# Column sums of three modulation parts moved in a transformer block with adaptive norms and expert lookup

**Trace summary.** How to read it: one execution, slowest core, us unless ns; L and a number is a source line. 1 busy time by engine, 2 the same in 40 slices (tenths; PEclk the granted TensorE clock), 3 DMA queues, 4 the chain that set the end, 5 groups by cost and what they waited for, 6 DMA issues and landing times.

```text
span 2088.6 us, 34199 instructions
## 1 busy us (share of the span) xinstructions
PE 1905.2 (91%) x10307; PEld 1630.8 (78%) x10307; DVE 1509.2 (72%) x2117; ACT 950.2 (45%) x1497; POOL 680.4 (33%) x411
## 2 busy tenths in 40 slices
PE   0489979799999999999999996689999999999997
PEld 0479758699888888888888885578887888888886
DVE  6898579763788889998876769977765555455555
ACT  1043333443444444445544448854444444444443
POOL 1000020000788888889964448710000000000000
PEclk9789959899999999999999999999999999999999
DMA  9979469991566666666677762048776666666554
GB/s 391 414 304 382 177 247 374 272 241 38 141 191 188 190 189 189 190 181 181 182 191 187 185 156 86 0 151 295 277 251 183 202 204 210 232 206 200 193 191 151
DMA packets 229618, 439.09 MB, mean 210 GB/s; under 512 B 23538, under 2 KB 158144, under 8 KB 216000
## 3 DMA queue, kind: packets, MB, share of 16 engines
q1 hardware_dynamic: 225648, 416.31, 63.0%
q0 software_dynamic: 3888, 22.14, 3.1%
q10 hardware_dynamic: 32, 0.01, 0.0%
HBM read 434.12 MB, written 4.21 MB: 210 GB/s over the span
## 4 chain that ended last, share of the span: by engine, by line
PE 74%; DVE 11%; DMA 5%; issue 4%; ACT 2%; POOL 1%; SPq 1%; DVEq 1%; ACTq 0%; POOLq 0%
PE ps L887 21%; PE ps L889 11%; PE ps L937 9%; PE ps L938 9%; PE ps L940 9%; DMA raw<-in_peer_v_dram 4%; PE ps L658 4%; PE ps L660 4%; PE ps L659 4%; DVE acc L1341 3%; PE ps L653 2%; DVE hotB L1764 2%; DVE hotB L1760 1%; DVE eL L1801 1%; POOL eL L545 1%
## 5 line engine op out<-in xcount | busy, mean ns | idle before, releaser
L887 PE MATMUL ps<-h,eH 128*128 128x512 f32 x2048 | 718.3, 395 | 6.2 <-POOL eL L545 6.1
L545 POOL TENSOR_TENSOR eL<-raw,eH 128x1024 fp32r<-128x1024 f32 x224 | 552.7, 2474 | 284.4 <-ACT eH L1195 282.7
L889 PE MATMUL ps<-h,eL 128*128 128x256 f32 x2048 | 574.6, 281 | 0.0
L1801 DVE TENSOR_TENSOR eL<-raw,eH 128x1024 fp32r<-128x1024 f32 x256 | 312.9, 1224 | 298.9 <-ACT eH L1288 298.9
L887 PEld LDWEIGHTS ps<-h,eH 128*128 128x128 f32 x2048 | 384.5, 188 | 97.6 <-POOL eL L545 8.8
L1288 ACT CAST eH<-raw 128x1024 fp32r<-128x1024 f32 x256 | 269.8, 1054 | 388.8 <-PE ps L940 315.6
L1195 ACT CAST eH<-raw 128x1024 fp32r<-128x1024 f32 x256 | 269.4, 1052 | 363.0 <-PE ps L889 298.1
L937 PE MATMUL ps<-eH,aH 128*128 128x512 f32 x1024 | 399.5, 390 | 7.1 <-DVE eL L1801 7.1
L938 PE MATMUL ps<-eL,aH 128*128 128x512 f32 x1024 | 399.1, 390 | 0.0
L1718 DVE STREAM_TRANSPOSE raw<-raw 128x1024 f32<-128x1024 f32 x256 | 317.1, 1242 | 104.1 <-DMA raw<-in_peer_u_dram 97.0
L889 PEld LDWEIGHTS ps<-h,eL 128*128 128x128 f32 x2048 | 387.7, 189 | 0.0
(11 more groups left out here) (266 smaller groups left out, 2427.2 us busy)
## 6 DMA issues: line engine op xcount, KB each, us to landing
raw<-in_peer_u_dram SPq DMA_DIRECT2D x1024, 128.0 KB, 2.9
raw<-in_peer_v_dram SPq DMA_DIRECT2D x256, 512.0 KB, 4.0
ring<-in_ada_w_dram SPq DMA_DIRECT2D x40, 2048.0 KB, 18.0
ring<-in_w_out_dram SPq DMA_DIRECT2D x8, 2048.0 KB, 12.5
ring<-in_peer_wq_dram SPq DMA_DIRECT2D x32, 512.0 KB, 17.5
piece<-in_ada_w_dram POOLq DMA_DIRECT2D x13, 1024.0 KB, 6.0
ring<-in_w_in_dram SPq DMA_DIRECT2D x6, 2048.0 KB, 15.0
ring<-in_w_uq_dram SPq DMA_DIRECT2D x2, 1536.0 KB, 9.2
```

The source lines that it names most:

```text
L545: pool.tensor_tensor(by_k(eL[:, j % RING, :]), turned(raw[:, j % RAW, :]), by_k(eH[:, j % RING, :].bitcast(F32)), ALU.subtract).then_inc(u ...
L887: pe.matmul(ps[:, bank, :], eH[:, slot, k * P:(k + 1) * P], h2[:, kk].rearrange("p a t -> p (a t)"), start=kk == 0, stop=False, skip_group ...
L889: mm = pe.matmul(ps[:, bank, 0:T], eL[:, slot, k * P:(k + 1) * P], h2H[:, kk, :], start=False, stop=kk == KT - 1, skip_group_check=True)
L1801: dve.tensor_tensor(eL[:, slot, :], raw[:, slot, :], eH[:, slot, :].bitcast(F32), ALU.subtract).then_inc(v_lo, 1)
```

**Starting point.**

- median of 3 runs: 2088.74 us (2082.75 to 2096.38)
- the profiled execution's own time: 2090.75 us
- its span: 2088.6 us
- TensorE matmul busy: 1905.2 us (91%)
- VectorE busy: 1509.2 us (72%)
- ScalarE busy: 950.2 us (45%)
- query heads (first L653 stage) begin: 203.37 us
- first turned probabilities (L775): 256.62 us
- output projection: 306.1 to 402.2 us
- transposes of the residual (L647) begin: 417.35 us
- first matmul of the experts' query projection: 426.74 us
- granted TensorE clock: 190 to 252.2 us, 252.2 to 256.7, 256.7 to 309.4: 1.00, 0.79, 0.50

**Reference program.**

```python
c_act = jax.nn.silu(c)
mod = c_act @ ada_w[l] + ada_b[l]
shift1, scale1, gate1, shift2, scale2, gate2 = jnp.split(mod, 6, axis=-1)
h = modulate(rms_norm(x, pre_mix_g[l]), shift1, scale1)
proj = h @ w_in[l]
...
y_pool = multiscale_pool(proj[..., :o1], pool_w[l], pool_scale[l])
y_mla = mla_attention(proj[..., o1:o2], proj[..., o2:o3], proj[..., o3:], cos, sin,
                      q_norm_g[l], w_uq[l], kv_norm_g[l], w_ukv[l])
y = jnp.concatenate([y_pool, y_mla], axis=-1) @ w_out[l]
x = x + gate1[:, None, :] * rms_norm(y, post_mix_g[l])
h = modulate(rms_norm(x, pre_ffn_g[l]), shift2, scale2)
y = peer_ffn(h, peer_wq[l], peer_sub_keys[l], peer_u[l], peer_v[l])
x = x + gate2[:, None, :] * rms_norm(y, post_ffn_g[l])
```

**Change tried.**

1. TensorE's column sums of gate1 (part 2) no longer run as a block ahead of the first turned probabilities: two of them follow each of the eight query heads (`gate_columns`).
2. VectorE does eight ada steps between the third pooling group and the rotation of the queries; in attention the steps of each head go from 4, 4, 2, 2, 2, 2, 2, 3, 3 to 2, 2, 2, 1, 2, 1, 2, 2, 2.
3. The column sums of shift2 (part 3) move from the middle of the output projection to behind it, next to those of scale2 (part 4), which now use another PSUM bank. VectorE reads both sums after it has written the residual x1, not before.
4. ScalarE does a square root of two constants ahead of the last sums of squares.
5. The low part of the first expert-query weight pair moves to where that of the second pair was, and that of the second pair moves into the loop behind the residual's transposes.

```diff
--- before.py
+++ after.py
@@ -619,7 +619,7 @@
 
             def ada_columns(i, bank):
 
-                pe.wait_ge(mod_read, i)
+                pe.wait_ge(mod_read, min(i, 3))
                 for h in range(2):
                     pe.wait_ge(ada_op, i * STEPS + STEPS - 1 + h)
                     sums = acc[(2 * i + h) % 4]
@@ -634,6 +634,17 @@
                             col = i * KT + h * 8 + j
                             mm = pe.matmul(ps[:, bank, col:col + 1], sums[:, j * P:(j + 1) * P], ones[:, 0:1],
                                            start=True, stop=True, skip_group_check=True)
+                    mm.then_inc(acc_used, 1)
+
+            def gate_columns(h):
+                if h == 0:
+                    pe.wait_ge(mod_read, 2)
+                if h % 4 == 0:
+                    pe.wait_ge(ada_op, 2 * STEPS + STEPS - 1 + h // 4)
+                for c in (2 * h, 2 * h + 1):
+                    mm = pe.matmul(ps[:, 1, 2 * KT + c:2 * KT + c + 1], acc[c // 8][:, c % 8 * P:(c % 8 + 1) * P], ones[:, 0:1],
+                                   start=True, stop=True, skip_group_check=True)
+                if h % 4 == 3:
                     mm.then_inc(acc_used, 1)
 
             def gate_rows(m, bank):
@@ -714,6 +725,7 @@
                     pe.wait_ge(cT_out, (4, 4, 4, 6)[h // 2])
                 mm_group(ps[:, KV_BANK[h // 2], (h % 2) * T:(h % 2 + 1) * T], lambda k: wuq[k // 2][:, k % 2, h, 0:NOPE],
                          lambda k: cT[:, k, :], 4).then_inc(qn_mm, 1)
+                gate_columns(h)
             pe.wait_ge(u_out, 8)
             for tt in range(TT):
                 mm_group(ps[:, 4 + tt, :], lambda k: cT[:, k, tt * P:(tt + 1) * P],
@@ -795,7 +807,6 @@
                     pe.wait_ge(pool_out, 2 * m + 2)
                     mm_group(ps[:, KV_BANK[m], :], lambda k: cT[:, 4 + k, tt * P:(tt + 1) * P],
                              lambda k: wkv[:, k, 4 * hh:4 * hh + 4, NOPE:2 * NOPE], 2).then_inc(v_mm, 1)
-            ada_columns(2, 1)
             pe.wait_ge(v_out, 4)
             for h in range(HEADS):
                 turn_probs(h)
@@ -823,9 +834,8 @@
                                     catL[:, k, tt * P:(tt + 1) * P], wh, wl, k == 0, k == KT - 1)
                     if k % 2:
                         mm.then_inc(w_used, 1)
-                if n == 1:
-                    ada_columns(3, 0)
-            ada_columns(4, 0)
+            ada_columns(3, 0)
+            ada_columns(4, 1)
 
 
             pe.wait_ge(diag2, 2)
@@ -1141,6 +1151,7 @@
                         gate_out(0, 1)
                     if n and j == 2:
                         y_squares(n - 1)
+            act.activation(stat[:, 60:62], ones[:, 0:2], ACT.Sqrt)
             y_squares(3)
             act.wait_ge(y_rc, 1)
             act.activation(stat[:, 38:40], stat[:, 36:38], ACT.Sqrt).then_inc(y_rs, 1)
@@ -1365,15 +1376,15 @@
                 seq(dve.tensor_tensor(gcol[:, m, :], gcol[:, m, :], vcols[:, post:post + KT], ALU.mult))
                 dve.nop().then_inc(gcol_ready, 1)
 
-            def scale_column(dst, i, bias, g):
-
-                seq(dve.scalar_tensor_tensor(dst, part_sums(i, 0), 1.0, vcols[:, bias:bias + KT], ALU.add, ALU.add))
+            def scale_column(dst, i, bank, bias, g):
+
+                seq(dve.scalar_tensor_tensor(dst, part_sums(i, bank), 1.0, vcols[:, bias:bias + KT], ALU.add, ALU.add))
                 dve.nop().then_inc(mod_read, 1)
                 seq(dve.tensor_tensor(dst, dst, vcols[:, g:g + KT], ALU.mult))
 
-            def shift_column(dst, i, bias):
-
-                seq(dve.tensor_tensor(dst, part_sums(i, 0), vcols[:, bias:bias + KT], ALU.add))
+            def shift_column(dst, i, bank, bias):
+
+                seq(dve.tensor_tensor(dst, part_sums(i, bank), vcols[:, bias:bias + KT], ALU.add))
                 dve.nop().then_inc(mod_read, 1)
 
             dve.wait_ge(silu_done, 1)
@@ -1412,9 +1423,9 @@
                 seq(dve.tensor_scalar(diag[:, tt, :], ident, stat[:, 4 + tt:5 + tt], None, ALU.mult))
                 dve.nop().then_inc(diag1, 1)
             ada(20)
-            scale_column(mod1[:, 0, :], 0, V_B1, V_G1)
+            scale_column(mod1[:, 0, :], 0, 0, V_B1, V_G1)
             ada(24)
-            shift_column(mod1[:, 1, :], 1, V_B0)
+            shift_column(mod1[:, 1, :], 1, 0, V_B0)
 
             dve.wait_ge(xn_out, KT)
 
@@ -1507,6 +1518,7 @@
                 seq(dve.tensor_copy(kp[:, 1:2, :], kp[:, 0:1, :]))
             dve.nop().then_inc(k_roped, 1)
             pool_group(2, WINDOWS[2])
+            ada(8)
             dve.wait_ge(qpe_mm, 2)
             for tt in range(TT):
                 rotate(qrope[:, tt, :].rearrange("p (h f) -> p h f", h=HEADS),
@@ -1545,7 +1557,7 @@
                 if h == 4:
                     gate_column(0, 2, 1, V_B2, V_PO1)
                 if h <= HEADS:
-                    ada(4 if h < 2 else 3 if h > 6 else 2)
+                    ada(1 if h in (3, 5) else 2)
 
             def gated_y(n):
                 for tt in range(TT):
@@ -1561,9 +1573,6 @@
                         dve.wait_ge(g1_in, 16)
                     if n and j == 4:
                         gated_y(n - 1)
-                    if n == 3 and j == 5:
-                        shift_column(mod2[:, 1, :], 3, V_B3)
-                        dve.nop().then_inc(mod2_ready, 1)
 
             dve.wait_ge(y_sq, 8)
             for tt in range(TT):
@@ -1571,8 +1580,6 @@
             inverse_mean(stat[:, 36:38], stat[:, 36:38], D)
             dve.nop().then_inc(y_rc, 1)
             gated_y(3)
-            scale_column(mod2[:, 0, :], 4, V_B4, V_G2)
-            dve.nop().then_inc(mod2_ready, 1)
             dve.wait_ge(y_out, 8)
             dve.wait_ge(y_rs, 1)
             for tt in range(TT):
@@ -1582,13 +1589,16 @@
                     dve.scalar_tensor_tensor(
                         x1q[:, tt, :].rearrange("p (k q l) -> p q k l", q=4, l=QUAD)[:, q], yv[:, q],
                         stat[:, 38 + tt:39 + tt], xv[:, q], ALU.mult, ALU.add).then_inc(x1_done, 1)
-            weight_low("wq", 0, 0)
+            shift_column(mod2[:, 1, :], 3, 0, V_B3)
+            dve.nop().then_inc(mod2_ready, 1)
+            scale_column(mod2[:, 0, :], 4, 1, V_B4, V_G2)
+            dve.nop().then_inc(mod2_ready, 1)
             dve.wait_ge(x1_sq, 1)
             for tt in range(TT):
                 seq(dve.tensor_reduce(stat[:, 40 + tt:41 + tt], stat[:, 52 + 4 * tt:56 + 4 * tt], AX_X, ALU.add))
             inverse_mean(stat[:, 42:44], stat[:, 40:42], D)
             dve.nop().then_inc(x1_rs, 1)
-            weight_low("wq", 0, 1)
+            weight_low("wq", 0, 0)
             dve.wait_ge(x1_rs, 2)
             for tt in range(TT):
                 seq(dve.tensor_scalar(diag[:, tt, :], ident, stat[:, 44 + tt:45 + tt], None, ALU.mult))
@@ -1603,7 +1613,7 @@
                 both = slice(2 * j, 2 * j + 2)
                 dve.tensor_tensor(h2L[:, both, :], h2T[:, both, :], h2H[:, both, :].bitcast(F32),
                                   ALU.subtract).then_inc(h2L_out, 1)
-                if j in (2, 4, 6):
+                if j in (0, 2, 4, 6):
                     weight_low("wq", 0, 1 + j // 2)
 
             for n in range(4):
```

**Predicted.** TensorE was taken to set the pace up to the experts' query projection, except in attention, where VectorE's steps share the chain. The terms -3 - 5.4 - 1.8 = -10 us gave 2079 us, range 2069 to 2089.

**After the run.** The kernel needs nearly the same time, 0.46% less.

| | before | after |
|---|---|---|
| median of 20 runs each | 2091.85 us (2082.75 to 2099.65) | 2080.54 us (2075.44 to 2090.93) |
| ratio | | 0.9954, 95% interval 0.9941 to 0.9968 |
| span of the profiled execution | 2088.6 us | 2081.9 us |

What follows compares the result with a forecast made beforehand.

Steps and rivals of the forecast that it cites:

- Shift columns out of the projection: Middle of output projection: 3.84 us of columns leave, matmuls behind finish about 1.6 us sooner at full clock, -5.4 us.
- Gate columns between the query heads: Ahead of the first turned probabilities: block goes, same matmuls return between TensorE-bound query heads, about +4.4 and -4.4, zero together.
- The danger named: Query heads: one-column matmuls pull the clock low, about 14 us of heads take 28, giving about 2093 us.
- Ada steps moved: Attention: two VectorE steps in each of the last two rounds, late load less likely, -3 us; earlier removed steps matter little.
- Attention's clock: If the clock also stays at its high level into attention, up to 8 us more come off; outside the sum.
- The end behind the projection: Behind output projection: residual no longer waits for columns, -1.8 us; some 9 us of columns run beside it and hide.
- The earlier square root: ScalarE's earlier square-root load was taken to be off the path, with no term in the sum.

Runs made afterwards that it cites:

- only the end part of the change: Kernel before with only shift columns behind the output projection, both sums read behind the residual, early square root, moved low parts: ratio 0.9985.

**Why the prediction was right in its sum and wrong at the end of the projection.**

**The outcome.** The change made the kernel about 9.6 us faster (ratio 0.9954, 0.9941 to 0.9968; medians 2091.85 and 2080.54 us). The main cause is two stages that got shorter by about 6 us each: the output projection, because the column sums of the second shift part no longer stand in its middle, and attention, through moved ada steps (4.0 us) and a clock that stays high longer (1.8 us). Behind the projection a new pause turned an expected gain of 1.8 us into a loss of 2.6. The forecast of -10 us held by luck: attention gained 2.9 us more than forecast, the projection 0.8 and the transposes 0.6, and the end behind the projection lost 4.4 us against its forecast.

**Shift columns out of the projection: predicted -5.4 us, measured -6.2.** The block had cost 3.84 us itself, and the 4.4 us of matmuls behind it had run at a mean clock of 0.63. With this part of the change alone the projection took 90.37 us instead of 96.51, as in the changed kernel (90.32). TensorE has no idle time in the projection before or after, so what leaves its program there leaves the time. Most of the miss is the start of the projection, where 2.1 us ran at the low clock instead of 3.4, which is worth about 0.65 us.

**Gate columns between the query heads: predicted zero, measured +0.05 us.** TensorE is the bound there too: the eight pieces added 3.6 us against a block of 4.35, and 0.68 us became a wait for ScalarE's copy of the values. The danger named, that the spread one-column matmuls pull the clock down, didn't come: the clock was 1.00 from 204 to 257 us.

**Ada steps moved: predicted -3 us, measured -4.0. A term that was too small.** A round is the time from the start of one head's turned probabilities to the next head's. The last two rounds of attention fell from 5.37 and 5.03 us to 3.90 and 3.88, 2.6 us, and with the steps alone put back they were 5.37 and 5.02 again. Missed was the second round, taken as off VectorE's path: with the steps moved but the gate sums in their old block, so at the same low clock as before, it took 6.90 us instead of 8.31. The 1.4 us are those of VectorE's normalisation at the end of the round, 0.72 us instead of 2.13. In the kernel before, and in every kernel where its two operations took over 2 us, GpSimd's large subtraction was still running; where they took 0.72 us it ended 0.25 us into them, as it had taken 4.52 us instead of 5.57 with fewer ada steps beside it. That this overlap is the cause is read from the timelines and not tested.

**Attention's clock: kept out of the sum as "up to 8 us", measured about -1.8.** The clock held at 1.00 for the first two heads (to about 269 us), which had run at 0.50. Their rounds went from 6.84 and 8.31 us to 5.29 and 6.63. Of these 3.2 us, 1.4 belong to the ada steps by the comparison above. The rest is the clock, and part of what it could give was lost in a wait: TensorE stood 3.32 us for VectorE ahead of the third turn, where the normalisation took 2.35 us, again beside GpSimd. With the gate sums back in one block the clock fell inside the block (1.00, then 0.50 after 2.3 us), and the rounds took 6.83 and 6.90. But the block alone doesn't decide. In the kernel before with only the end part of the change the same block ran through at 1.00, the clock fell in the first head behind it, and untouched code was 2.6 us faster (0.9 ahead of the turned probabilities, 1.7 in attention). Nor do spread columns alone: with them kept and only the ada steps put back, the clock fell in the first head, at about 259 us, and the second round took 8.32 us. The four profiled kernels that have both moves all ran the first two rounds in 5.3 and 6.6 us. So how much of the 1.8 us is owed to the spread columns, and how much to where the fall happened to lie, stays open. The Trainium skill, in "TensorE: Matmul & The Clock Gate" (Part 1: The HAM clock gate), says that the gate watches activity on a clock of its own, not tied to the kernel, so that the turning point moves. The traces agree that the point moves: behind the first matmul of the same block of 32, at the same place of two programs that are alike up to there, the clock fell after about 2.5 us in the one and after 5.5 us in the other.

**The end behind the projection: predicted -1.8 us, measured +2.6. This is the step that failed.** The step said that the residual x1 no longer waits for the columns, and that some 9 us of columns run beside it on TensorE and hide. The residual did start at once, 3.6 us behind the projection's end instead of 5.4. But the sums took 14.1 us: after 154 of 256 recorded matmuls TensorE stood still for 4.20 us, with no semaphore to wait for. It did so at the same place of the program in every kernel that has the 256 in one block and full DMA queues (4.03 to 4.42 us in five kernels). The cause is the supply of instructions. One 16 KB instruction packet lies in that time, and TensorE went on 2.8 to 2.9 us behind it in all six kernels that paused. With the loads of the next weights held back a little, the packet came 4.5 us into the block instead of 6.2 and the pause was 2.19 us. With more of them held back, so that the queues were empty, it came 1.0 us into the block, the pause was gone, the sums took 9.8 us, and the stretch took 13.4 us instead of 17.7, which is 1.7 us less than before the change, the gain that was forecast. The two blocks of 128 before the change ran without a pause at the same full queues. What isn't shown is when the packet had been asked for. About half of the cost came through VectorE's order: with its reads of the sums moved behind the residual's mean square the stretch took 15.6 us, with the pause still there. The earlier square root was off the path, as said: before the change it was done at 405.1 us, ahead of the gated product at 405.83.

The Trainium skill, "Runtime: NRT & Kernel Launch" (Instruction fetch mechanics), says that instructions are refilled in 16 KiB blocks of 256 over a DMA queue of the sequencer's own, and that this is mostly hidden, because issue is slower than the fill. The trace agrees on the block (0.02 MB in one packet). It doesn't agree on hidden: with the DMA queues at a busy share of 1.07 TensorE stood 4.2 us. The measurement decides.

**What to carry to other kernels.**

Work moved off the path into a burst of very short instructions isn't free even if it fits the gap by its duration: here 256 one-column matmuls and their weight loads ran 4.8 us and then stood 4.2 us until an instruction packet had come through full DMA queues. Read the "issue" pieces of the chain, look for the instruction packet in the DMA view, and keep such bursts short or the queues clear ahead of them. And on an engine without slack, a block that is taken out gives back its own time and that of low-clock matmuls behind it: here a block of 3.84 us gave back 6.2 us.

**What was not expected of the hardware.**

- TensorE paused 4.0 to 4.4 us for instructions in a burst of short matmuls with full DMA queues, 2.19 us where the queues were draining and the instruction packet came 4.5 us into the burst, and not at all with empty ones.
- A block of 32 recorded one-column matmuls ran 3.46 us at the full clock in one kernel and dropped to 0.50 after 2.3 us in another. The same code in attention's first two rounds took 13.5 us in one and 15.2 in the other of two kernels that are alike up to there.
- Two small VectorE operations took 2.13 to 2.35 us in seven kernels where GpSimd worked on a large subtraction at the same time, and 0.72 us in the one where it ended 0.25 us into them.
